# A single first expert index, and a new TensorE order, in a fused attention and expert block

## The edit

The step `early` now searches the places of the eight largest scores in both lists first, and computes the first expert index from the two largest scores alone: the largest sum is that of the two largest. It hands this index over by itself, GpSimd issues the first gather on it, and the other seven early indices follow as a second hand-over; the counts of the hand-overs shift by one. In `PLAN`, the query product of the second pair of heads, `("q", 0, 1)`, now stands ahead of the second head's own query, `("q1", 1)`; the last values, `("v", 0, 1)`, and the last modulation row, `("modrow", 7)`, follow, and the scores of the second head, `("s1", 1, z)`, come behind them. Ring places 6 and 7 are now held until `("q1", 1)`.

```diff
@@ PLAN
-    + [("piece", 0, 0), ("early",), ("wsumb", 11), ("q1", 1), ("s1", 1, 0), ("s1", 1, 1), ("q", 0, 1), ("modrow", 7)] + [("piece", 0, j) for j in range(1, EXP_PIECE)] + [("v", 0, 1)]
+    + [("piece", 0, 0), ("early",), ("wsumb", 11), ("q", 0, 1), ("q1", 1), ("v", 0, 1), ("modrow", 7), ("s1", 1, 0), ("s1", 1, 1)] + [("piece", 0, j) for j in range(1, EXP_PIECE)]
     + [("piece", 0, j) for j in range(EXP_PIECE, PIECES)] + AFTER_HEAD0
@@ hand_over
-                    dve.wait_ge(e_ready, NT * PH + 1)
+                    dve.wait_ge(e_ready, NT * PH + 2)
@@ early
                     own.settle()
+                    for z in range(2):
+                        own.then(nc.vector.max_index(i16[:, z, 0:n], v16[:, z, 0:n], both[:, z, :]))
+                    own.settle()
+                    nc.vector.scalar_tensor_tensor(e_all[:, 0:1], i16[:, 0, 0:1], float(NK), i16[:, 1, 0:1], ALU.mult, ALU.add).then_inc(e_ready, 1)
                     own.then(nc.vector.tensor_tensor(sums.rearrange("p (i j) -> p i j", i=n), v16[:, 0, 0:n].unsqueeze(2).broadcast_to(square),
                                                      v16[:, 1, 0:n].unsqueeze(1).broadcast_to(square), ALU.add))
-                    own.then(nc.vector.max_index(i16[:, 0, 0:n], v16[:, 0, 0:n], both[:, 0, :]))
                     own.settle()
                     own.then(nc.vector.max(best[:, 0:n], sums))
-                    own.then(nc.vector.max_index(i16[:, 1, 0:n], v16[:, 1, 0:n], both[:, 1, :]))
                     own.settle()
...
-                    hand_over(0, slice(0, n))
+                    hand_over(0, slice(1, n))
@@ gpsimd
-            empty = {0: [("v", 1, 1)], 6: [("q", 0, 1)], 4: [("v", 0, 1)], 2: [("wo", 1, g, 0) for g in range(2)]}
+            empty = {0: [("v", 1, 1)], 6: [("q1", 1)], 4: [("v", 0, 1)], 2: [("wo", 1, g, 0) for g in range(2)]}
...
-                    pool.wait_ge(e_ready, i // TOPK + min(i, 1) + 1)
-                if i == TOPK // 2:
-                    pool.wait_ge(e_ready, 2)
+                    pool.wait_ge(e_ready, i // TOPK + 2 * min(i, 1) + 1)
+                if i in (1, TOPK // 2):
+                    pool.wait_ge(e_ready, 2 if i == 1 else 3)
```

## What the kernel has to compute

```python
def peer_ffn(h, w_q, sub_keys, u_tab, v_tab):
    q = (xt @ w_q).reshape(T, PEER_HEADS, PEER_DK)
    s1 = jnp.einsum('thd,nd->thn', q[..., :half], sub_keys[0]).astype(jnp.float32)
    s2 = jnp.einsum('thd,nd->thn', q[..., half:], sub_keys[1]).astype(jnp.float32)
    v1, i1 = lax.top_k(s1, PEER_TOPK)
    v2, i2 = lax.top_k(s2, PEER_TOPK)
    cand = (v1[..., :, None] + v2[..., None, :]).reshape(T, PEER_HEADS, PEER_TOPK * PEER_TOPK)
    vals, pos = lax.top_k(cand, PEER_TOPK)
    e = (jnp.take_along_axis(i1, pos // PEER_TOPK, -1) * PEER_N_KEYS
         + jnp.take_along_axis(i2, pos % PEER_TOPK, -1))
    g = jax.nn.softmax(vals, axis=-1).astype(h.dtype)
    ...
        pre = jnp.einsum('cd,chkd->chk', xc, u_tab[ec])
        a = jax.nn.gelu(pre, approximate=False) * gc
        return jnp.einsum('chk,chkd->cd', a, v_tab[ec])
```

## The kernel as it stood

| what | value |
|---|---|
| time, median of 3 runs | 809.75 us (809.62 to 810.78) |
| the profiled execution's own time, and its span | 807.5 us, 805.7 us |
| busy share: TensorE, VectorE, ScalarE, GpSimd | 85%, 72%, 43%, 37% |
| moved by DMA | 323.74 MB, mean 402 GB/s |
| of this by the gathers' queue | 268.45 MB, 80.4% of the 16 engines' span |
| rate in most slices (1/40 of the span each) after the first eleven | 420 to 423 GB/s |
| rate in the seventh slice (about 121 to 141 us) | 228 GB/s |
| the chain that ended last | DMA 48%, TensorE 29%, VectorE 7%, ScalarE 7% |

### One profiled run, no edit

One profiled execution on the slowest core, in us unless ns is written; L12 is line 12 of the kernel. 1 busy time (PEld: TensorE's weight loads), 2 busy tenths in 40 slices (PEclk: granted clock), 3 DMA queues, 4 the chain that ended last, 5 costly groups with the idle time before them and its releaser, 6 DMA issues.

```text
span 805.7 us, 7335 instructions
## 1 busy us (share of the span) xinstructions
PE 682.6 (85%) x1988; PEld 325.9 (40%) x1988; DVE 580.9 (72%) x1351; ACT 348.5 (43%) x999; POOL 298.3 (37%) x264
## 2 busy tenths in 40 slices
PE   8999998899899898887979778787878777878885
PEld 4887646355544463543323223232222222222221
DVE  4566968987878987777777878767576757674455
ACT  0013332666774744344545345434353434343333
POOL 1000001334543663645555435353434343434340
PEclk9999999999999999997989999999999999999998
DMA  9999996999999999999999999999999999999992
GB/s 297 379 399 417 413 417 228 403 403 417 396 421 421 421 421 420 421 422 420 422 421 423 420 423 422 421 421 421 421 422 421 421 422 421 421 422 420 421 417 115
DMA packets 57357, 323.74 MB, mean 402 GB/s; under 512 B 6178, under 2 KB 16738, under 8 KB 21218
## 3 DMA queue, kind: packets, MB, share of 16 engines
q0 software_dynamic: 37296, 268.45, 80.4%
q1 hardware_dynamic: 18994, 53.50, 17.3%
q10 hardware_dynamic: 1026, 1.32, 0.5%
HBM read 322.18 MB, written 1.07 MB: 401 GB/s over the span
## 4 chain that ended last, share of the span: by engine, by line
DMA 48%; PE 29%; DVE 7%; ACT 7%; issue 4%; SPq 3%; POOL 2%; DVEq 0%; POOLq 0%; ACTq 0%
DMA ring<-in_experts,e_all 42%; PE bank L528 19%; PE bank L550 5%; DVE ring L899 3%; DMA x<-in_x 3%; PE bank L517 2%; SPq L401 2%; DMA ring<-in_experts,e_last 2%; ACT diag L737 1%; DMA ring<-in_w 1%; POOL ring L1222 1%; ACT L724 1%; ACT weight L728 1%; DVE acc L1055 1%; PE bank L599 1%
## 5 line engine op out<-in xcount | busy, mean ns | idle before, releaser
L528 PE MATMUL bank<-ring,diag 128*128 128x512 f32 x956 | 471.8, 630 | 103.7 <-ACT diag L737 99.4
L1222 POOL DMA_INDIRECT ring<-in_experts,e_all x253 | 288.0, 1138 | 481.0 <-PE bank L528 292.8
L528 PEld LDWEIGHTS bank<-ring,diag 128*128 128x128 f32 x956 | 173.7, 196 | 379.5 <-ACT diag L737 210.0
L899 DVE CUSTOM_DVE_ANT_0 ring<-ring,T_h 128x1024 f32<-128x1024 f32 x128 | 156.7, 1225 | 109.3 <-DMA ring<-in_experts,e_all 106.8
L899 DVE CUSTOM_DVE_ANT_0 ring<-ring,h 128x1024 f32<-128x1024 f32 x128 | 156.6, 1224 | 63.6 <-DMA ring<-in_experts,e_all 60.7
L724 ACT ACTIVATE gel<-pre 128x1 f32<-128x1 f32 x256 | 51.8, 202 | 307.4 <-DVE pre L899 306.4
L737 ACT ACTIVATE diag<-consts,weight 128x128 f32<-128x128 f32 x239 | 95.9, 401 | 7.8
L728 ACT ACTIVATE weight<-gel,g_all 128x1 f32<-128x1 f32 x256 | 75.4, 295 | 9.3
L1055 DVE SCALAR_TENSOR_TENSOR acc<-ring,cact,acc 128x512 f32<-128x512 f32 x56 | 42.1, 752 | 4.3 <-DMA ring<-in_w 2.1
L550 PE MATMUL bank<-hT_yT,lnw 128*128 128x256 f32 x128 | 30.4, 396 | 0.9 <-DVE hT_yT L1020 0.9
L724 ACT ACT_TABLE_LOAD x23 | 29.5, 1283 | 0.4
(11 more groups left out here) (197 smaller groups left out, 568.6 us busy)
## 6 DMA issues: line engine op xcount, KB each, us to landing
ring<-in_w SPq DMA_DIRECT2D x16, 1024.0 KB, 14.3
H_s<-in_w SPq DMA_DIRECT2D x7, 1024.0 KB, 14.3
ring<-in_w SPq DMA_DIRECT2D x12, 512.0 KB, 10.7
ring<-in_w SPq DMA_DIRECT2D x16, 256.0 KB, 6.6
lnw<-in_w SPq DMA_DIRECT2D x4, 1024.0 KB, 17.7
ring<-in_experts,e_all POOLq DMA_INDIRECT x253
H_s<-in_w SPq DMA_DIRECT2D x5, 512.0 KB, 8.8
lnw<-in_w SPq DMA_DIRECT2D x4, 512.0 KB, 8.6
```

The costliest lines, as they stand in the source:

```text
L528: last = nc.tensor.matmul(tile_sum(t)[n], diag[:, m % DIAGS, :], ring[:, RING_AT[i], D + CH * n:D + CH * n + CH], start=(s == 0), stop=(s ...
L899: nc.vector.tensor_tensor_reduce(ring[:, r, 0:D], ring[:, r, 0:D], h2[i // SLOTS], 1.0, 0.0, ALU.mult, ALU.add, pre[:, i % PAIR:i % PAIR + ...
L1222: nc.gpsimd.indirect_dma_start(ring[:, r, :], None, A["experts"], bass.IndirectOffsetOnAxis(ap=e_all[:, i:i + 1], axis=0)).then_inc(slot_i ...
```

## Timing with the edit

The edit cost 0.51% of the run time.

The changed kernel takes 811.50 us (median of 16 runs, 809.74 to 815.96) against 807.62 us for the kernel before in the runs beside it (16 runs, 806.23 to 810.78; these took in more runs than the three behind the 809.75 us ahead). The ratio is 1.0051, with a 95% interval of 1.0035 to 1.0067: slower by about 4 us. The profiled executions took 807.5 and 810.09 us, with spans of 805.7 and 808.3 us, so they show 2.6 us of it.

A forecast was written before the change was run, and what follows sets the result against it. The expert stream, near 421 GB/s from about 150 us, was taken as the bound. A 1.8 us earlier start, taken back by a 2.7 us dry spell, plus about 1 us of later consumption gave +2 us: 811.7 us, range 807.9 to 814.8.

The forecast's parts named there:

- The chain by which it costs: TensorE's values, 7.03 us, delay modulation row and exponential; first expert consumed about 4.9 us later, seventh gather near 157.3 us.
- The gain: At the opening, the first index comes near 135.9 us, not 137.69, so the first gather starts about 1.8 us earlier.
- The dry spell: Transfers run out near 156 us, before the seventh gather's data near 159: 2.7 us, taking back the 1.8 us.
- the later consumption of the slots: After the first expert's late consumption, with ScalarE nearly full, about another 1 us lost.
- The other outcome that the prediction named: DMA queue lasts until the seventh gather, the earlier start stands whole, 808 us; chance of faster 0.20.

## Looking back

### Why the direction was right and the size too small

**The main cause.** The change made the kernel 0.51% slower (ratio 1.0051, 1.0035 to 1.0067; about 4 us) because it puts the last values, 7.03 us on TensorE, ahead of the last modulation row and of the second head's scores. With this one step moved back behind them, and all else of the change kept, the ratio to the kernel before was 0.9999 (0.9987 to 1.0012). With the new plan alone it was 1.0060 (1.0043 to 1.0077), with the new first index alone 0.9999 (0.9987 to 1.0011).

**The chain by which it costs was forecast, and holds, with luck in its last number.** The prediction said that the modulation row would end near 148.9 us, the first head's exponential start near 151.3, the first expert be consumed 4.9 us later, and the seventh gather, which needs its place in the ring, go near 157.3 us. In the trace the row ends at 148.34 (147.32 + 1.02), the exponential starts at 150.59, the first slot's matmuls start at 154.13 instead of 150.23, and the seventh gather goes at 157.87 instead of 152.46. That start is 3.9 us later, and not 4.9. The seventh gather is as late as forecast only because the first slot's matmuls then took 3.46 us instead of 1.96, at a granted clock of 0.50 (154 to 157 us) instead of 1.00, which the prediction had not seen.

In front of the first dot product VectorE had two waits: 2.57 us for the modulation row, whose input buffer the remaining indices need, and then, with these indices ready, 0.94 us for the exponential. The second wait comes from ScalarE's order. The exponential had its input at 145.26 us (the maxima's differences, 144.96 + 0.30), but ScalarE stood for 7.93 us before the copy of the second head's scores, which comes first in its order. A table load of 1.28 us, which ran in idle time before (at 142.14 us), then stood between the copy and the exponential. During the last 3.6 us of that wait of 7.93 us the exponential's input was ready. Without the wait for the exponential the first dot product would have started near 150.8 us (151.71 - 0.94, an estimate), against 147.81 before; so the modulation row alone would account for about 3 of the 3.9 us, and the late exponential alone for all of them. Neither wait was taken out by itself.

**The gain was the term that failed.** The prediction subtracted 1.8 us for the first gather's earlier start, and came to +2 us. The gather did start 1.86 us earlier (136.28 against 138.14 us). But with the new first index alone the ratio was 0.9999 (0.9987 to 1.0011), so that the earlier start by itself gained about 1 us at the most, and by the median nothing. Six places are all that the ring has at the opening, and the seventh gather needs one of them back. The place comes free when the first slot is consumed, and in that run its dot product started at 147.84 us, as before (147.81), behind VectorE's own work and with no wait for the data; the seventh gather went at 152.49 us, as before (152.46). The bytes that came early, 0.98 MB up to 156 us, were mostly missing later, 0.79 MB from 156 to 180 us. Without the term the sum is 3.7 us, close to the 4 measured; that is arithmetic and no proof, as the forecast dry spell was worked out with the early start in it. What the earlier start is worth together with the new order stays open: the ratio was 1.0051 with it and 1.0060 without it, and the intervals overlap.

**The dry spell and what follows it were larger than forecast.** The prediction expected the transfers to run dry for 2.7 us before the seventh gather's data; from 156 to 160 us the DMA moved 74 instead of 424 GB/s, which is 3.3 us of the usual 421 GB/s. For the later consumption of the slots it added about 1 us; from 160 to 180 us another 2.1 us of bytes is missing (5.5 us from 156 to 180, less 3.3). Against this stand 2.9 us of bytes that came earlier, up to 156 us, and the net is the 2.6 us by which the two profiled spans differ. The medians differ by 3.9 us; the rest was not seen in these two executions. The other outcome that the prediction named, that the queue lasts until the seventh gather, did not come: from 157 to 158 us the DMA moved 8 GB/s.

The depth of the dry spell does not set the time by itself: with the new order alone, whose first gather was not early, no window of 4 us behind 156 us fell under 291 GB/s, and with TensorE's idle time filled by 20 matmuls of ones the DMA moved 190 instead of 74 GB/s from 156 to 160 us. These two lost as much as the change within their intervals (ratios 1.0060 and 1.0047), and in all three the first slot's matmuls started only at 154 to 155 us.

**Luck in the absolute time.** The forecast of 811.7 us lies close to the measured 811.50 us partly by luck: it was +2 us on a time of 809.75 us, and in the runs beside those of the change the kernel before took 807.62 us. As a difference, the forecast was half of what was measured.

### What to carry to other kernels

Here a ring of buffers fed on a nearly saturated DMA (busy share 1.00 from 156 to 180 us in the kernel before, at 406 GB/s), and an earlier first transfer brought nothing that could be measured while the first buffer came free no earlier. So follow the chain to the first release, not to the first landing. When a long product is moved forward on one engine, list what moves back behind it, and follow that on every other engine that runs the same order of steps. Here a copy that waited there held up an exponential whose input had been ready for 3.6 us.

### What the runs showed of the hardware

TensorE's granted clock fell to 0.50 in the idle time that the change made, and stayed at 1.00 where matmuls of ones filled it. Narrow windows of the changed kernel (granted clock third from the end):

```profile
152.00:154.00 2.00, 0.00 (x0) 0.00 (x0) 2.00 (x9) 1.86 (x6) 0.00 (x0) 0.94 1.03 434
154.00:155.00 1.00, 0.87 (x1) 0.50 (x2) 1.00 (x4) 0.57 (x2) 0.00 (x0) 0.50 1.01 426
155.00:156.00 1.00, 1.00 (x3) 0.37 (x2) 0.97 (x7) 0.79 (x3) 0.00 (x0) 0.50 0.97 410
156.00:157.00 1.00, 1.00 (x3) 0.31 (x1) 1.00 (x2) 0.00 (x0) 0.00 (x0) 0.50 0.44 172
157.00:158.00 1.00, 1.00 (x4) 0.45 (x3) 0.98 (x5) 0.52 (x3) 0.13 (x1) 0.91 0.02 8
```

TensorE had done nothing for 5.36 us, and the first slot ran at 0.50: its four matmul instructions took 3.46 us, against 1.96 in the run where 20 matmuls of ones had filled the gap and the clock stayed at 1.00. The prediction had not seen this. With the plan alone, again behind 5.36 us without a matmul, the clock was 0.53 from 152 to 156 us, and the four took 3.75 us. With 36 matmuls of ones it was 1.00 in that window, and the four took 1.88 us. The gap filled by 20 put the seventh gather 1.5 us earlier, measured from the first (20.1 against 21.6 us), but the kernel stayed at a ratio of 1.0047 (1.0030 to 1.0064) to the kernel before, against 1.0051, so the clock was a visible cost in the trace and not a measurable one in the time.

One matmul of 128 columns in float32, by a 128x128 tile, was two instructions and 0.23 us (8.30 us for 36) at a granted clock of 1.00, twice the 0.12 us that had been assumed for it; the 72 instructions came one every 0.12 us (8.30 / 72).
